# First conditioning weights in two column halves, with the compressed keys and values accumulated over the first half's features in between

## The chip, the cores and the metric

The kernel runs on one core of a Trainium2 chip. The metric is the device time of one launch in microseconds (us). A core has TensorE (PE, matrix products, whose loads of the stationary operand are shown as PEld), VectorE (DVE), ScalarE (ACT), GpSimd (POOL) and SyncE (SP, which here only issues transfers), each with an instruction stream of its own. They meet by semaphores. Transfers run on 16 DMA engines.

## The reference, cut to what matters

A decoder trunk of two layers over 512 tokens of 1024 features, in f32. What matters here is how the first layer begins:

```python
cond = jax.nn.silu(c)                          # (1, 1024)
ada = cond @ ada_w[0] + ada_b[0]               # ada_w[0]: 1024 x 6144
sh_a, sc_a, g_a, sh_f, sc_f, g_f = jnp.split(ada, 6, axis=-1)
h = x * (1.0 + sc_a[:, None, :]) + sh_a[:, None, :]
proj = h @ w_in                                # queries, kc, vc, ksl, vsl, kw, vw, gates
```

Each product of `h` sums over all 1024 features, so it needs every column of `sh_a` and `sc_a`. `kc` and `vc` (256 columns each) are what the compressed branch of the sparse attention works on. Attention, a mixture of experts, a second layer with sliding-window attention and a second mixture follow; the change doesn't touch them.

## The kernel before, in words

`T` = 512 tokens lie in 4 tiles of 128 rows (`NT`), `D` = 1024 features in 8 blocks of 128 (`KD`). `PART` = 2048 are the columns of `sh_a` and `sc_a`, the first third of layer 0's conditioning. Weights come into a ring of three slots and a fourth one (`KTV`); `items` says which slot a matrix takes, `landed` counts what has arrived in a slot. SP issues its transfers in program order, and a wait in its stream holds up all that stand behind it.

The kernel's eight PSUM banks are handed out by `plan(name, engines, banks)`: each letter is a job, a bank that PE fills and that ACT ("A") or DVE ("D") evacuates. Without a list of banks a job takes the next of banks 0 to 3 in a round robin (`turns`). `wait_bank` makes PE wait until the last job on the same bank has been evacuated; `wait_evacuated` waits for the jobs of a name; `product` counts filled banks.

The order on PE is written out by hand (`@block.tensor`, from line 966): three transposes per feature block of x for the blocks 0 to 2 (`turn("hT0", ...)`), then three blocks of the compressed bias table (`bias_compressed`, 96 small bf16 products each), then `cond @ ada_w` in three chunks of 3, 3 and 2 feature blocks (`first_ada`), with the fourth bias block behind the first chunk and two position transposes behind the second. `ada_rows_of` makes four products of 512 columns for each feature block, with a stationary operand 32 wide (`cond32`, only its first column filled), each in its own strip of 32 partitions of one bank (`row`, bank 7). An f32 product is two matmul instructions with a load each. DVE adds the bias rows `BB[:, 0, :]` (`store_bias`, line 1647); PE turns the four rows into columns (job `ada0`, 4 products with 4 moving columns); DVE copies them to `adaC` (line 1692). PE makes the remaining 23 transposes of x, and ACT (line 1431) and DVE (line 1698) evacuate each feature block of x, modulated by its column pair, into `HT`. Then `by_columns` computes kcvc in four quarters of 128 columns, each over 8 feature blocks in its own bank, evacuated by ACT with `split_halves` (line 1448, four instructions); ksvs and kwvw follow in the same manner (lines 1038 to 1045 in part).

Beside this, DVE accumulates the rest of the conditioning in "late pieces" of 128 rows and 1024 columns (`late_piece`, lines 1668 and 1671), 16 to a row; SP brings them with `pieces(first, last)` into five buffers, each of which waits until DVE is done with its last content. `reduce_rows` sums a finished row over the partitions on PE, behind ksvs, behind the hidden products, and behind the compressed values. POOL starts the transfer of the bias table (`toeplitz_rows`) once kcvc has landed.

SP's order before: `c`, the bucket table, x, chunk 0 (3 MB), the bias rows, chunk 1 (3 MB), chunk 2 (2 MB), kcvc (2 MB), a late piece, ksvs once chunk 0 has been used, more pieces, kwvw once the last chunk has been used.

## Time and profile before

| | us |
|---|---|
| three runs | 1102.18, 1099.94, 1102.91; median 1102.18 |
| the profiled execution | 1103.3 |
| its span on the core | 1101.6, at a mean granted TensorE clock of 0.927 |

The profile is of one execution. Its times count from the start of the span. Busy time of PE is that of matmuls whose ends are modelled. "PEclk" is the granted clock of TensorE, 1.00 being full speed and 0.50 half of it. A bracket such as [1.08 <-DVE WORK L1647] says how long an engine was idle before the instruction and what ended it; "issue" is that nothing the profile shows ended it. L12 is line 12 of the kernel. L903 and L930 are lines of helpers (`mm`, `turn`) and cover many uses, so the tiles tell them apart: `ring,WORK` are the conditioning sums, `ident,WORK` their columns, `HT,KTV` kcvc, `HT,ring` ksvs.

### The profile page before, as it was taken

How to read it: one execution, taken by the hardware profiler on the slowest of the kernel's cores; microseconds unless marked ns; L12 is line 12 of the kernel's file. 1: busy time of each engine (PE TensorE's matmuls, PEld its weight loads, DVE VectorE, ACT ScalarE, POOL GpSimd, SP SyncE). 2: the span in 40 equal slices, each digit the busy share in tenths (PEclk: the TensorE clock that was granted, in tenths of full speed). 3: DMA queues.
4: the chain of work that ended last, by engine and by line, in shares of the span. 5: the costliest groups of instructions: out<-in, count | busy, mean ns of one | idle time of the engine just before them, and what ended most of it. 6: DMA issues, size and time to landing. Idle time of an engine off the chain costs nothing.

```text
span 1101.6 us, 16166 instructions
## 1 busy us (share of the span) xinstructions
PE 940.4 (85%) x6205; PEld 469.7 (43%) x6205; DVE 510.6 (46%) x1301; ACT 288.1 (26%) x818; POOL 232.5 (21%) x316
## 2 busy tenths in 40 slices
PE   6999997989898889839999938999989829999940
PEld 4446763545555544413333307445544413333310
DVE  1245733575658634462334236444434462333327
ACT  1122213454445620211121104244530211112100
POOL 4100011343334520021111111054540010211101
PEclk9999998999899999959999978999999959999985
DMA  8999963345523044355899645020253274899742
GB/s 323 406 370 367 355 254 104 107 135 194 208 96 97 1 171 174 126 215 211 333 419 403 260 179 206 11 85 21 89 206 146 103 273 166 333 413 403 299 160 105
DMA packets 65741, 234.81 MB, mean 213 GB/s; under 512 B 7959, under 2 KB 22383, under 8 KB 51163
## 3 DMA queue, kind: packets, MB, share of 16 engines
q1 hardware_dynamic: 56540, 210.29, 50.3%
q0 software_dynamic: 9120, 23.43, 5.7%
q8 instruction: 52, 0.85, 0.3%
q14 instruction: 29, 0.24, 0.1%
HBM read 223.10 MB, written 25.27 MB: 225 GB/s over the span
## 4 chain that ended last, share of the span: by engine, by line
PE 80%; DVE 10%; issue 3%; DMA 3%; ACT 2%; POOL 1%; POOLq 0%; SPq 0%; DVEq 0%; ACTq 0%
PE ps L903 71%; PE ps L1098 4%; PE ps L1259 2%; DVE X L2038 1%; DVE WORK L1765 1%; DMA O<-answers 1%; PE ps L1166 1%; PE ps L1297 1%; DMA WORK<-tokens,slot_rows 1%; DMA X<-in_x 1%; ACT WORK L1514 1%; DVE stats L2043 1%; DMA answers<-WORK,slot_rows 1%; ACT HT L1555 1%; PE ps L930 0%
## 5 line engine op out<-in xcount | busy, mean ns | idle before, releaser
L903 PE MATMUL ps<-ring,HT 128*32 128x512 f32 (+2 forms) x1856 | 292.9, 589 | 7.8 <-DVE HT L1992 5.5
L903 PE MATMUL ps<-HT,ring 128*128 128x512 f32 x320 | 152.8, 615 | 4.7 <-ACT G L1502 3.1
L903 PEld LDWEIGHTS ps<-ring,HT 128*32 128x32 f32 (+1 forms) x1856 | 92.7, 117 | 117.0 <-issue 108.1
L1514 ACT ACTIVATE WORK<-WORK,mins 128x128 f32<-128x128 f32 (+5 forms) x192 | 101.2, 528 | 135.6 <-DVE mins L1765 135.5
L903 PE MATMUL ps<-ring,O 128*128 128x512 f32 (+1 forms) x288 | 118.9, 572 | 0.7 <-ACT O L1539 0.7
L805 POOL TENSOR_SCALAR WORK<-WORK,small,GT 128x128 f32<-128x128 f32 (+3 forms) x128 | 83.0, 658 | 147.8 <-DVE small L1773 147.7
L903 PE MATMUL ps<-KTV,HT 128*32 128x512 f32 x576 | 88.7, 612 | 6.2 <-ACT HT L1555 6.2
L903 PEld LDWEIGHTS ps<-HT,ring 128*128 128x128 f32 x320 | 57.3, 192 | 77.3 <-issue 74.2
L1098 PE MATMUL ps<-ident,WORK 128*128 128x128 f32 x432 | 67.0, 284 | 21.8 <-ACT G L1526 15.9
L903 PEld LDWEIGHTS ps<-ring,O 128*128 128x128 f32 x288 | 55.9, 206 | 60.1 <-issue 59.2
L2002 DVE TENSOR_TENSOR WORK<-WORK,ps 128x256 f32<-128x256 f32 x24 | 10.1, 421 | 150.1 <-issue 85.9
L1098 PEld LDWEIGHTS ps<-ident,WORK 128*128 128x128 f32 x432 | 50.4, 144 | 68.3 <-issue 38.1
L903 PE MATMUL ps<-KTV,XT 64*128 64x256 f32 (+3 forms) x384 | 74.7, 467 | 2.4 <-DVE mins L1765 2.4
L821 POOL DMA_INDIRECT answers<-WORK,slot_rows x24 | 27.4, 1141 | 233.9 <-DVE WORK L2012 233.9
L1780 DVE COPY G<-ps 128x128 f32<-128x128 f32 (+3 forms) x96 | 43.3, 451 | 70.9 <-PE ps L1098 70.9
L1765 DVE CUSTOM_DVE_ANT_0 WORK<-ps,WORK 128x128 f32<-128x128 f32 (+3 forms) x128 | 57.5, 486 | 39.3 <-PE ps L903 39.2
L807 POOL TENSOR_SCALAR WORK<-WORK,small 128x256 f32<-128x256 f32 (+1 forms) x64 | 53.1, 842 | 84.9 <-DVE small L1773 84.9
L903 PE MATMUL ps<-G,KTV 128*64 128x128 f32 x864 | 70.3, 291 | 0.0
L2012 DVE SCALAR_TENSOR_TENSOR WORK<-ps,HT,G 128x512 f32<-128x512 f32 x48 | 33.8, 746 | 57.5 <-PE ps L903 57.5
L903 PEld LDWEIGHTS ps<-G,KTV 128*64 128x64 f32 x864 | 48.0, 141 | 19.4 <-issue 18.5
L1555 ACT ACTIVATE HT<-ps,adaC 128x128 f32<-128x128 f32 x104 | 38.9, 457 | 55.6 <-PE ps L1259 55.6
L1575 ACT ACTIVATE WORK<-ps 128x256 f32<-128x256 f32 x24 | 9.2, 383 | 167.5 <-PE ps L903 167.5
(234 smaller groups left out, 1043.8 us busy)
## 6 DMA issues: line engine op xcount, KB each, us to landing
ring<-in_ada_w SPq DMA_DIRECT2D x80, 512.0 KB, 5.6
ring<-in_moe_w_gate SPq DMA_DIRECT2D x24, 1024.0 KB, 9.1
ring<-in_moe_w_up SPq DMA_DIRECT2D x24, 1024.0 KB, 11.2
ring<-in_moe_w_down SPq DMA_DIRECT2D x24, 1024.0 KB, 9.7
KTV<-in_moe_w_gate SPq DMA_DIRECT2D x8, 1024.0 KB, 8.8
KTV<-in_moe_w_up SPq DMA_DIRECT2D x8, 1024.0 KB, 11.5
KTV<-in_moe_w_down SPq DMA_DIRECT2D x8, 1024.0 KB, 11.8
ring<-in_ada_w SPq DMA_DIRECT2D x2, 3072.0 KB, 18.1
```

The costliest lines, as they stand in the source:

```text
L805: ins = nc.gpsimd.tensor_scalar(p, p, inverse[:, u % 4, a:a + 1], GT[:, i, g:g + 1], ALU.mult, ALU.mult)
L807: ins = nc.gpsimd.tensor_scalar(p, p, inverse[:, u % 4, a:a + 1], None, ALU.mult)
L821: return nc.gpsimd.indirect_dma_start(answers[layer], bass.IndirectOffsetOnAxis(ap=rows, axis=0), src, None, bounds_check=2 * T - 1, oob_i ...
L903: return nc.tensor.matmul(out, lhsT, rhs, start=start, stop=stop)
L1098: last = nc.tensor.transpose(ps[4 + a][:, k * P:(k + 1) * P], LP[:, u % 4, a, k * P:(k + 1) * P], ident[:, :])
L1166: last = nc.tensor.transpose(bank(j)[:, k * P:(k + 1) * P], X[:, i, cols[4 * h + k]], ident[:, :])
L1259: last = nc.tensor.transpose(ps[banks[k // 4]][:, (k % 4) * P:(k % 4 + 1) * P], src[:, k::KD], ident[:, :])
L1514: last = nc.scalar.activation(p, p, ACT.Exp, scale=-1.0, bias=mins_of[:, u % 4, a:a + 1], accum_out=sums_of[:, u % 4, a:a + 1])
L1555: last = nc.scalar.activation(dst[:, k0 + k, :], src[:, k * P:(k + 1) * P], ACT.Identity, bias=adaC[:, layer, 2, k0 + k:k0 + k + 1], scale ...
L1765: last = nc.vector.tensor_tensor_reduce(LP[:, u % 4, a, 0:ext], ps[u % 2 * 2 + a][:, 0:ext], B[:, pair % 2, a, full - ext:full], 1.0, sink ...
L1780: nc.vector.tensor_copy(PT[:, v % 2, 1, 0:ext], ps[5][:, 0:ext]).then_inc(S["ptb"], 1)
L2012: last = nc.vector.scalar_tensor_tensor(Y[:, r % 2, h * 512:(h + 1) * 512], ps[6 + h][:, :], by_slot[:, r, 3:4], G[:, layer, 1, h * 512:(h ...
```

## The change

- The conditioning weights come as four items instead of three: column halves 0 and 1 of both the shift and the scale, each in two parts of 4 feature blocks (`ada00`, `ada01`, `ada10`, `ada11`, 2 MB each as two transfers). A row of a transfer is 512 columns, where it was 2048. The last one shares a slot with `ada01`, and SP waits for the sums of the first half before it issues it.
- kcvc comes as two transfers, the first four feature blocks ahead of `ada10`, the others behind `ada11`.
- `first_sums` sums one half: even feature blocks go to strips 0 and 1 of the bank, odd ones to strips 2 and 3, so four strips work at a time, as before. `first_columns` then adds the two strips of each value, by two accumulating products with 2 moving columns for each of 4 column blocks.
- The order on PE is: sums and columns of half 0, transposes of x for blocks 0 to 3, two quarters of kcvc over features 0 to 511, bias block 3, position transposes, sums of half 1, transposes for blocks 4 to 6, the third quarter over features 0 to 511, columns of half 1, the last transposes, the fourth quarter over features 0 to 511, and then all four quarters over the other features.
- kcvc's four jobs hold banks 0 to 3 by list, and most new jobs have banks by list; ksvs goes on in the round robin.
- `plus` gets a fourth column, `BB` a fourth block of rows, with memsets on POOL; DVE and ACT follow the new order.

```diff
-        plan("biasc", "AAAA")
-        plan("pos", "AA")
-        plan("row", "D", [7])
-        plan("ada0", "D")
+        plan("biasc", "AAA")
+        plan("half0", "D", [7])
+        plan("cols0", "D", [2])
         plan("hT0", "ADA", [4, 5, 6])
-        plan("hT0b", "DADAD")
-        plan("kcvc", "AAAA")
+        plan("hT3", "D", [3])
+        plan("last_biasc", "A", [4])
+        plan("pos", "AA", [5, 6])
+        plan("half1", "D", [7])
+        plan("cols1", "D", [7])
+        plan("hT4", "ADA", [4, 5, 6])
+        plan("hT7", "D", [7])
+        plan("kcvc", "AAAA", [0, 1, 2, 3])
         plan("ksvs", "AAAAAA")
...
-        for name, n in (("ada0", 0), ("ada1", 1), ("ada2", 2), ("kcvc", 3), ("ksvs", 0), ("kwvw", 2), ("w1k", 1), ("w1v", 0),
...
+        for name, n in (("ada00", 0), ("ada01", 1), ("ada10", 2), ("ada11", 1), ("kcvc", 3), ("ksvs", 0), ("kwvw", 2), ("w1k", 1), ("w1v", 0),
...
+        def ada_part(half, part):
+            return slot(f"ada{half}{part}")[:, 0:4096].rearrange("p (k r n) -> p k r n", k=4, r=2)
...
-            def ada_item(q, after):
-                k0, n = sum(CHUNK[:q]), CHUNK[q]
-                name = f"ada{q}"
-                load(name, slot(name)[:, 0:n * PART].rearrange("p (k n) -> p k n", k=n),
-                     t["ada_w"][0, k0 * P:(k0 + n) * P, 0:PART].rearrange("(k p) n -> p k n", p=P), after)
+            def ada_item(half, part, after):
+                name = f"ada{half}{part}"
+                rows = t["ada_w"][0, part * 512:(part + 1) * 512, 0:PART]
+                for r in range(2):
+                    if after is not None:
+                        for s, v in after:
+                            sp.wait_ge(s, v)
+                    sp.dma_start(ada_part(half, part)[:, :, r, :],
+                                 rows[:, r * D + half * 512:r * D + half * 512 + 512].rearrange("(k p) n -> p k n", p=P))\
+                        .then_inc(landed[items[name][0]], 16)
...
-            ada_item(0, None)
+            ada_item(0, 0, None)
+            ada_item(0, 1, None)
             sp.wait_ge(prep, 1)
-            bias_rows((0, 0), BB[:, 0, :])
+            for half, c in enumerate((0, 3)):
+                sp.dma_start(BB[0:HD:32, c, :], t["ada_b"][0, 0:PART].rearrange("(r h n) -> r h n", r=2, h=2)[:, half, :])\
+                    .then_inc(bias_in, 16)
             bias_rows(CHUNKS[0], rows_of(0))
             bias_rows(CHUNKS[1], rows_of(1))
-            ada_item(1, None)
-            ada_item(2, None)
-            projection("kcvc", None)
+            kcvc = slot("kcvc")[:, 0:KD * 512].rearrange("p (k n) -> p k n", k=KD)
+            sp.dma_start(kcvc[:, 0:4, :], win[0:512, c0:c0 + 512].rearrange("(k p) n -> p k n", p=P)).then_inc(first_rows, 16)
+            ada_item(1, 0, None)
+            ada_item(1, 1, used(["half0"]))
+            load("kcvc", kcvc[:, 4:KD, :], win[512:D, c0:c0 + 512].rearrange("(k p) n -> p k n", p=P))
             pieces(0, 1)
-            projection("ksvs", [(ada_used, 1)])
-            pieces(1, 3)
-            sp.wait_ge(ada_used, 2)
-            pieces(3, 5)
-            projection("kwvw", used(["row"]))
+            projection("ksvs", None)
+            pieces(1, 5)
+            projection("kwvw", used(["half1"]))
             pieces(5, 12)
-            matrix("w1k", t["cmp_k_w1"][0], None)
+            matrix("w1k", t["cmp_k_w1"][0], used(["half1"]))
             pieces(12, 24)
-            sp.wait_ge(product, stage["ada0"][-1] + 1)
+            sp.wait_ge(product, stage["cols1"][-1] + 1)
             bias_rows(CHUNKS[2], rows_of(2))
             matrix("w1v", t["cmp_v_w1"][0], used(["ksvs"]))
             pieces(24, 42)
...
+            def first_sums(half):
+                j, = stage[f"half{half}"]
+                for part in range(2):
+                    wait_item(pe, f"ada{half}{part}")
+                    for kk in range(4):
+                        k = 4 * part + kk
+                        for r in range(2):
+                            n = 32 * (2 * (k % 2) + r)
+                            last = mm(bank(j)[n:n + 32, :], cond32[:, k, :], ada_part(half, part)[:, kk, r, :], k < 2, k >= KD - 2)
+                last.then_inc(product, 1)
...
+            def first_columns(half):
+                j, = stage[f"cols{half}"]
+                wait_bank(pe, j)
+                wait_evacuated(pe, f"half{half}")
+                for c in range(4):
+                    src = BB[:, 3 * half, c * P:(c + 1) * P]
+                    mm(bank(j)[:, 2 * c:2 * c + 2], src, ident[:, 0:HD:32], True, False)
+                    last = mm(bank(j)[:, 2 * c:2 * c + 2], src, ident[:, HD:P:32], False, True)
+                last.then_inc(product, 1)
...
+            def keys_values_rows(js, half):
+                w = as_matrix("kcvc")
+                for n, j in js:
+                    if half == 0:
+                        wait_bank(pe, j)
+                    for k in range(4 * half, 4 * half + 4):
+                        if n == 0:
+                            of = [*stage["hT0"], *stage["hT3"], *stage["hT4"], *stage["hT7"]][k]
+                            pe.wait_ge(evac[jobs[of]], nth[of])
+                        last = mm(bank(j)[:, :], w[:, k, n * P:(n + 1) * P], HT[:, k, :], k == 0, k == KD - 1)
+                    if half:
+                        last.then_inc(product, 1)
...
-            first_ada(0).then_inc(ada_used, 1)
+            first_sums(0)
+            first_columns(0)
+            turn("hT0", X, 0, NT - 1, NT)
+            turn("hT3", X, 3, 0, NT)
+            pe.wait_ge(first_rows, 16)
+            quarters = list(enumerate(stage["kcvc"]))
+            keys_values_rows(quarters[:2], 0)
             bias_compressed(3)
-            first_ada(1).then_inc(ada_used, 1)
             pe.wait_ge(small_in, 16 * 6)
             for b, j in enumerate(stage["pos"]):
                 wait_bank(pe, j)
                 nc.tensor.transpose(bank(j)[:, 0:CK], pos16[:, b, :], ident[0:CK, 0:CK]).then_inc(product, 1)
-            first_ada(2).then_inc(product, 1)
-            j, = stage["ada0"]
+            j, = stage["half1"]
             wait_bank(pe, j)
-            wait_evacuated(pe, "row")
-            for c in range(4):
-                last = mm(bank(j)[:, 4 * c:4 * c + 4], BB[:, 0, c * P:(c + 1) * P], ident[:, 0:P:32], True, True)
-            last.then_inc(product, 1)
-            turn("hT0", X, 0, NT - 1, NT)
-            turn("hT0b", X, 3, 0, NT)
+            first_sums(1)
+            turn("hT4", X, 4, 0, NT - 1)
+            keys_values_rows(quarters[2:3], 0)
+            first_columns(1)
+            turn("hT4", X, 4, NT - 1, NT)
+            turn("hT7", X, 7, 0, NT)
+            keys_values_rows(quarters[3:], 0)
             wait_item(pe, "kcvc")
-            by_columns(stage["kcvc"], as_matrix("kcvc"), (0, P, 2 * P, 3 * P), HT, [*stage["hT0"], *stage["hT0b"]])
+            keys_values_rows(quarters, 1)
...
-            dve.wait_ge(bias_in, 48)
-            j, = stage["row"]
-            store_bias(None, j, BB[:, 0, :], 2)
-            j, = stage["ada0"]
-            arrived(j)
-            nc.vector.tensor_copy(adaC[:, 0, 0:2, :].rearrange("p r (j c) -> p r j c", c=4),
-                                  bank(j)[:, 0:16].rearrange("p (c r j) -> p r j c", c=4, r=2)).then_inc(evac["D"], 1)
+            dve.wait_ge(bias_in, 64)
+
+            def first_columns(half):
+                j, = stage[f"half{half}"]
+                store_bias(None, j, BB[:, 3 * half, :], 3)
+                j, = stage[f"cols{half}"]
+                arrived(j)
+                nc.vector.tensor_copy(adaC[:, 0, 0:2, 4 * half:4 * half + 4],
+                                      bank(j)[:, 0:8].rearrange("p (c r) -> p r c", r=2)).then_inc(evac["D"], 1)
+                wait_evacuated(dve, f"cols{half}")
...
+            first_columns(0)
             modulated("hT0", 0)
-            modulated("hT0b", 3)
+            modulated("hT3", 3)
+            first_columns(1)
+            modulated("hT4", 4)
+            modulated("hT7", 7)
```

## Rows read from the trace of the kernel before

**Rows 1.** The page's first part, engines: busy us (share of the span) xinstructions.
```profile
PE 940.4 (85%) x6205; PEld 469.7 (43%) x6205; DVE 510.6 (46%) x1301; ACT 288.1 (26%) x818; POOL 232.5 (21%) x316
```
**Rows 2.** Chain of work that ended last, 0 to 110 us: start, duration, what.
```profile
11.82 2.18 PE ps L930 x9
...
19.71 2.33 issue
...
38.81 0.76 DVE WORK L1647
```
**Rows 3.** Timeline of PE, 24 to 75 us: start, duration, operation, tiles, count [idle before].
```profile
24.37 5.35 PE L903 MATMUL ps<-ring,WORK 128*32 128x512 f32 x24
29.65 2.60 PE L903 MATMUL ps<-WORK 33*128 33x16 bf16 x96
32.19 4.26 PE L903 MATMUL ps<-ring,WORK 128*32 128x512 f32 x24
...
36.70 1.93 PE L903 MATMUL ps<-ring,WORK 128*32 128x512 f32 x16
...
40.59 2.77 PE L930 MATMUL ps<-ident,X 128*128 128x128 f32 x23
43.21 27.70 PE L903 MATMUL ps<-HT,KTV 128*128 128x512 f32 x64
```
**Rows 4.** Timeline, the column turns: weight loads and matmuls.
```profile
39.67 0.97 PEld L903 LDWEIGHTS ps<-ident,WORK 128*128 128x128 f32 x8 [1.96 <-issue]
39.70 1.02 PE L903 MATMUL ps<-ident,WORK 128*128 128x4 f32 x8 [1.08 <-DVE WORK L1647]
```
**Rows 5.** Stretches: us, busy and count of PE, PEld, DVE, ACT, POOL, PEclk, DMA, GB/s.
```profile
24.40:29.70 5.30, 5.30 (x27) 1.00 (x26) 0.00 (x0) 0.60 (x1) 0.00 (x0) 1.00 1.01 419
33.50:36.50 3.00, 3.00 (x17) 0.56 (x10) 0.00 (x0) 0.00 (x0) 0.00 (x0) 0.50 1.04 388
43.50:70.50 27.00, 27.00 (x64) 11.96 (x63) 6.80 (x8) 4.82 (x13) 1.76 (x4) 1.00 1.03 402
...
75.00:150.00 75.00, 75.00 (x328) 52.09 (x326) 43.55 (x37) 15.87 (x32) 2.49 (x5) 1.00 0.97 350
150.00:1101.00 951.00, 801.85 (x5308) 384.34 (x5308) 448.72 (x1240) 259.17 (x758) 212.21 (x263) 0.92 0.50 190
```
**Rows 6.** Timeline of ACT, the modulated rows.
```profile
40.99 2.79 ACT L1431 ACTIVATE HT<-ps,adaC 128x512 f32<-128x512 f32 x4 [3.93 <-DVE adaC L1692]
```
**Rows 7.** Timeline: the last evacuation of kcvc, and ksvs on PE.
```profile
70.95 1.55 ACT L1448 ACTIVATE O<-ps 64x256 f32<-64x256 f32 x4 [5.32 <-PE ps L903]
...
70.75 13.90 PE L903 MATMUL ps<-HT,ring 128*128 128x512 f32 x32
```
**Rows 8.** Stretches as in rows 5; landing of kcvc; first request (SP), first use (PE).
```profile
0.00:24.00 24.00, 13.65 (x294) 10.32 (x294) 3.72 (x9) 2.72 (x5) 13.44 (x41) 1.00 0.83 307
0.00:30.00 30.00, 19.65 (x340) 12.00 (x341) 3.72 (x9) 3.32 (x6) 13.44 (x41) 1.00 0.86 331
...
KTV<-in_nsa_w_in SPq DMA_DIRECT2D x1, 2048.0 KB, 32.8
...
7.50 2.48 SPq L481 DMA_DIRECT2D KTV<-in_nsa_w_in  x1
...
2.35 0.41 SPq L508 DMA_DIRECT2D WORK<-in_c  x1
...
3.91 0.24 PE L959 MATMUL ps<-ident,WORK 8*128 8x8 f32 x1 [3.91 <-DMA WORK<-in_c]
```
**Rows 9.** Timeline: late pieces on DVE (69.9: the sixth; 90.9: the seventeenth), reductions on PE.
```profile
69.92 7.57 DVE L1671 SCALAR_TENSOR_TENSOR O<-ring,cond,O 128x1024 f32<-128x1024 f32 x6 [9.42 <-DMA ring<-in_ada_w]
...
90.93 0.75 DVE L1668 TENSOR_SCALAR G<-ring,cond 128x1024 f32<-128x1024 f32 x1
...
98.39 1.06 PE L903 MATMUL ps<-O,first_one 128*32 128x512 f32 x8
...
154.53 1.06 PE L903 MATMUL ps<-O,first_one 128*32 128x512 f32 x8 [0.20 <-DVE O L1671]
```

More of the change, by code:

```diff
@@ L149, in build @@
         routw = w2[:, :, :, :].rearrange("p b m n -> p (b m n)").rearrange("p (k e) -> p k e", k=KD)
-        plus = sb("plus", [P, 3])
+        plus = sb("plus", [P, 4])
         BC = XT[:, 0:NT * NCP * NH].rearrange("p (i n h) -> p i n h", i=NT, n=NCP)
@@ L382, in wait_item @@
         def wait_item(eng, name):
-            s, before = items[name]
-            eng.wait_ge(landed[s], before + 16)
+            s, before, n = items[name]
+            eng.wait_ge(landed[s], before + n)
         x_in, c_in, small_in, oh_in, lncol_in, folded, routw_in = map(
@@ L752, in _ @@
             steps.link(nc.gpsimd.memset(plus[0:HD, 2:3], 0.0))
+            steps.link(nc.gpsimd.memset(plus[:, 3:4], 0.0))
+            steps.link(nc.gpsimd.memset(plus[32:HD, 3:4], 1.0))
             nc.gpsimd.memset(rows_of(2), 0.0)
@@ L968, in bias_compressed @@
             def bias_compressed(i):
-                j = stage["biasc"][i]
+                j = [*stage["biasc"], *stage["last_biasc"]][i]
                 wait_bank(pe, j)
@@ L976, in bias_compressed @@
                 last.then_inc(product, 1)
-            def first_ada(q):
-                j, = stage["row"]
-                wait_item(pe, f"ada{q}")
-                w = slot(f"ada{q}")[:, 0:CHUNK[q] * PART].rearrange("p (k n) -> p k n", k=CHUNK[q])
-                for kk in range(CHUNK[q]):
-                    k = sum(CHUNK[:q]) + kk
-                    last = ada_rows_of(j, cond32[:, k, :], w[:, kk, :], k == 0, k == KD - 1)
-                return last
+            def first_sums(half):
[29 more added lines that the diff above has]
+                        last.then_inc(product, 1)
             pe.wait_ge(table_split, 1)
@@ L1421, in _, with bias_block @@
             nc.scalar.activation(cond[:, :], bank(j)[:, 0:KD], ACT.Silu).then_inc(evac["A"], 1)
+            def bias_block(i, j):
+                copy(BC[:, i, :, :].rearrange("p n h -> p (n h)"), j, bank(j)[:, 0:NCP * NH], -1.0)
             for i, j in mine("biasc"):
-                copy(BC[:, i, :, :].rearrange("p n h -> p (n h)"), j, bank(j)[:, 0:NCP * NH], -1.0)
-            for b, j in mine("pos"):
-                act.wait_ge(pos_zero, 1)
-                copy(pos32[:, b, :, 0], j, bank(j)[:, 0:CK])
+                bias_block(i, j)
             def modulated(name, k0):
@@ L1440, in modulated_tile @@
                 last.then_inc(evac["A"], 1)
-            wait_evacuated(act, "ada0")
+            wait_evacuated(act, "cols0")
             modulated("hT0", 0)
-            modulated("hT0b", 3)
+            (_, j), = mine("last_biasc")
+            bias_block(3, j)
+            for b, j in mine("pos"):
+                act.wait_ge(pos_zero, 1)
+                copy(pos32[:, b, :, 0], j, bank(j)[:, 0:CK])
+            wait_evacuated(act, "cols1")
+            modulated("hT4", 4)
             act.wait_ge(pos_zero, 1)
```

17 lines of the change are left out of this document (7 added, 10 removed).

## The prediction

> **What bounds the kernel now.** I read the page first: TensorE (PE) is busy for 85% of the span [rows 1]. That alone doesn't say what the first stage waits for, so I went to the chain of work that ended last, up to 110 us [rows 2]. The reader is to see that once the input x has landed and its transposes begin at 11.82 us, every step is PE's, one after the other, but for two holes: 2.33 us without a named releaser at 19.71, and about 1 us around 38.81, in which PE waits for VectorE to evacuate the row sums. No step of the chain past 11.82 is a transfer; the rows left out there are PE's. The timeline of PE names the steps [rows 3]: transposes of x, the compressed bias in tiny bf16 products, the conditioning sums in three chunks (24, 24 and 16 matmuls with 32-wide weights) with the fourth bias block between the first two, the position transposes, the column turns (8 matmuls), the other 23 transposes, and at 43.21 the 64 matmuls of the compressed keys and values (kcvc), up to 70.75, where ksvs follows without a hole.
>
> The transfers run beside this at full load: 7.4 MB have moved by 24 us and 9.9 MB by 30 us (307 and 331 GB/s times the time, with the first 4 us nearly empty) [rows 8], some 0.42 MB a us. But they are ahead of PE. By bytes, OH, x and the first chunk of conditioning weights (0.27, 2.1 and 3.1 MB and 0.25 of small ones) were in by about 20 us and used at 24.37; the second chunk by about 27.5, used at 32.19; the third by about 33, used at 36.70. kcvc landed last before use: 32.8 us after its issue at 7.50, so 40.3, against a first use at 43.21 [rows 3, 8]. So the point of the change, having kcvc begin while half of the conditioning weights is still under way, shortens a wait that this execution does not show. Keys, values and sums are all PE's work, in one order; what they can hide of one another is only DMA time and the hand-offs to VectorE and ScalarE (ACT). The forecast is therefore a count of what PE must do and wait for between 24.37 and the start of ksvs.
>
> **Sums.** Before: 8 blocks of k by 4 strips; after: two halves of 8 by 2. Both are 32 products, 64 matmuls in rounds of four strips, so 16 rounds. What differs is the speed of a round. The third chunk did 4 rounds in 1.93 us, 0.43 us each and a tail of 0.2, with a granted clock of 1.00; the second did 6 in 4.26, and the clock fell to 0.50 in it (33.5 to 36.5) [rows 3, 5]. The first chunk took 5.35 for 6 rounds, 0.86 each: twice 0.43, so it ran at the lower level (1.2 GHz against 2.4) though its row says 1.00 [rows 3, 5]. I go by the durations. Speed came back between 29.7 and 32.2, then, after the bias block of 2.60 us of tiny products, it fell, for some 3.4 us. Before, the sums thus lost 6 x 0.43 = 2.6 us to the slow start and about 1.7 us (3.4 halved) after the bias block. After: the first half starts at the same 24.37 and has 8 rounds, the first 6 or 7 of them slow: 6.5 x 0.43 = 2.8 us lost. If the fourth bias block (now between two kcvc quarters and the second half's sums) costs the same 1.7 us again, the sums come to +0.2 us. Bounds: -1.5 (no such fall) to +1 (all 8 slow, and some of the column work behind them).
>
> **Columns.** Before, 4 products with 4 moving columns: 8 matmuls in 1.02 us, with 8 weight loads of a 128x128 tile in 0.97 us [rows 4], so the load sets the time, 0.128 us a pair, however few columns move. After, each half has 4 blocks and two accumulating products in each, 16 matmuls, 32 in all. Extra: 24 x 0.128 = +3.06 us, all on PE's path, since nothing on PE lies beside them. The nearest other rows bound it: the tiny products behind a load of 128 bf16 columns took 2.60/96 = 0.027 us each (24 of them 0.65 us), and the first transposes, twice as long as later ones, 2.18/9 = 0.24 us (5.8 us for 24) [rows 2, 3]. I take 3.06, since the same instruction with the same tile is in the row.
> By the Trainium skill (TensorE: Matmul & The Clock Gate, LDWEIGHTS) a weight load costs its columns over 1.2 GHz, and the number of rows or moving columns doesn't enter. By it the 24 pairs would cost an estimated 2.6 us rather than 3.1, and it speaks against this change: moving columns were halved, loads quadrupled.
>
> **The hand-offs.** Before: 1.08 us of idle PE between the last sum and the columns (VectorE's 0.76 us and both hand-overs) [rows 2, 4]. After: the same once, behind half 0; behind half 1, nine transposes (9 x 0.12 us, from 2.77/23) and a kcvc quarter (8 x 0.43 = 3.4 us, from 27.70/64) cover VectorE's 0.76 [rows 3], so 0. If that cover were gone it would cost 1.1 us. Behind the columns of half 0, PE has only 3 + 4 transposes left (0.85 us) before kcvc's first product; VectorE's copy must end, then ACT's first modulated row. ACT began at 40.99, 0.27 us behind the columns' end (39.70 + 1.02), and four rows took 2.79 us, so the first is done about 1.1 us (0.27 + 0.8) behind them [rows 4, 6]. So +0.25 us. The next rows come faster than PE's 0.86 us a product. Behind the columns of half 1, three transposes (0.36 us) cover the copy, and a kcvc quarter covers the modulation.
>
> **A bank wait that is new.** Before, kcvc took the banks 0 to 3 of the round robin and ksvs began with bank 0, free for 20 us. Now kcvc has banks 0 to 3 by hand, and the round robin counts on from 7, so ksvs begins with bank 3, the bank of kcvc's last quarter. PE must wait until ACT has evacuated it: in the trace, this evacuation (line 1448) runs from 70.95 for 1.55 us, while PE begins ksvs at 70.75 [rows 7]. So ksvs would begin at 72.50 and a hand-over of 0.05 to 0.15 (two of them share 1.08 - 0.76 = 0.32 us around VectorE's evacuation [rows 2, 4]) instead: +1.8 us. Queued behind this wait is all of PE. Bounds 1.6 to 2.2; it can't be below 1.6 unless ACT is early. Later banks repeat the old distances, shifted by 3.
>
> **Everything else at nothing.** GpSimd's memset of the bias rows grows by a third, and two tiny ones are added ahead of `prep`, for which ACT's silu and SP's bias rows wait; both are needed only behind 24.37, when the first sums begin. Bias rows and position rows on ACT and VectorE: beside PE. The late pieces on VectorE now start behind the last modulation, at about 58 us; but piece 5 landed only at 69.9 [rows 9], so their pace is that of the transfers. Reduction of row 0 has 7 us of slack: 16 pieces were done at 91, PE came at 98.39 [rows 9].
>
> **SP's queue.** It now stops ahead of the last quarter of the conditioning weights until the first half's sums are done (30.7 to 31.3 us). Queued behind this wait: second half of kcvc, piece 0, ksvs. What was asked for by then (OH, x, three quarters, half of kcvc, small ones: 0.27 + 2.1 + 6.3 + 1.05 + 0.25) is 9.9 MB, moved by 30 us at the old rate [rows 8]. So the DMA engines stand still for about 1 us plus the way of a new request, 1.5 us (c: issued 2.35, used 3.91 [rows 8]). The last quarter lands at about 38, needed at about 48; kcvc's second half at 41, needed at 60: cost 0. Bound upwards: the DMA engines are full up to 150 us, so 2.5 us are pushed back; PE is late by more than that itself, and at 154.53 it waited 0.20 us for the last early piece, so this shows only beyond the 5 us that PE loses anyway: 0 to 2 us.
> The Trainium skill (DMA: Bandwidth & Descriptors, Anatomy of one DMA) gives a fixed cost of about 2 us per transfer outside its bytes. By it the hole would be an estimated 3 us, still less than PE's delay.
>
> **The sum.** +0.2 sums, +3.06 columns, +0.25 first modulated row, +1.8 bank = +5.3 us at the start of ksvs, 76.1 instead of 70.75. From there PE is busy for all of 75 to 150 us [rows 5], so nothing absorbs it; what is late next, the queries and last pieces, is asked for behind PE's kwvw and moves along. The profiled execution took 1103.3 us (span 1101.6 and 1.7 around it), which gives 1108.6. It lies 1.1 us above the median of the three runs, 1102.2, so I forecast 1107.5 us.
>
> **Rivals.** (1) No fall of the clock: the bias block no longer costs TensorE its speed, because kcvc's dense products stand ahead of it. For it: in the sums at 36.7 and all kcvc the clock stayed at 1.00. Against: before, sums stood ahead of the block too, and it fell. That takes 1.7 us: 1105.8. (2) Not slower, the other side: the hole of 2.33 us at 19.71 ends. It stands in the middle of 96 tiny products, with no semaphore in the code there, while the DMA engines are full [rows 2, 8]; weights now come in rows of 2 KB instead of 8, and if the hole is PE waiting for its own instructions behind these, shorter rows let them through. It decides once more than 2 us of it go and the fall of (1) stays out too: 1107.5 - 2.3 - 1.7 = 1103.5, no change. (3) The DMA hole is worse than its bytes, because 2 KB rows are slower: the stretches in which kcvc and ksvs came, in rows of 2 KB, ran at 388 and 402 GB/s, against 419 before [rows 5]. If the transfers fall behind by over 5 us, PE waits at the first late row: 1110. (4) The rest of the program meets other stretches of the lower clock: a mean clock of 0.92 over the last 951 us [rows 5] is 0.08 x 951 = 76 us of full-speed time lost; a change in that of a twentieth is 4 us either way, 1103.5 or 1111.5. (5) The change doesn't do what it says: were kcvc's first half to wait for its weights, they would have to land later than 35 us; by bytes they are in at 26.
>
> **Chances.** Forecast 0.50 (own range 1105.5 to 1109.5), (1) 0.18, (2) 0.08, (3) 0.08, (4) 0.14 (half of it each way), (5) 0.02. Range for 8 in 10: from 1101.5, which takes in (2) and (4), to 1111. About 0.3% (3.3 us) is what a measurement of this kernel can tell from no change. Slower beyond that, over 1105.5: the forecast, most of (1), (3) and half of (4), 0.68. Faster than 1098.9 would need several of the gains at once, or a wait that this execution doesn't show: 0.08. The same: 0.24.
>
> **What would show it.** Right: columns as two groups of 16 matmuls, about 2.0 us each; PE waiting about 1.8 us for ACT line 1448's like just before ksvs; ksvs at about 76 us; no PE wait for a ring or KTV transfer before it; SP's stop at 31 with a dip in the DMA row. Wrong: ksvs before 73 us, the 2.33 us hole gone or moved, a clock of 1.00 through the second half's sums, or a wait for DMA at the first rows.

## The result, and the profile after

The changed kernel took 1110.4 us (median of 7 runs, 1103.4 to 1110.7) against 1102.9 for the kernel before (7 runs beside them, 1099.9 to 1106.2): a ratio of 1.0050, 95% interval 1.0032 to 1.0067. By the ratio it is slower by about 5.5 us (3.5 to 7.4). The two medians lie further apart, 7.5 us, because four of the seven times lie within 0.3 us of 1110.6. In five more runs its median was 1107.7 and the ratio 1.0044 (1.0026 to 1.0062). The profiled execution took 1107.3 us, its span 1105.4 at a mean clock of 0.926, 3.8 us more than the span before.

The timeline of PE, as in [rows 3], for the changed kernel (L918 is `mm`, L945 `turn`):

```profile
21.86 2.40 PE L918 MATMUL ps<-WORK 33*128 33x16 bf16 x82 [2.15 <-issue]
24.19 4.98 PE L918 MATMUL ps<-ring,WORK 128*32 128x512 f32 x32
30.25 1.92 PE L918 MATMUL ps<-ident,WORK 128*128 128x2 f32 x16 [1.08 <-DVE WORK L1698]
32.03 0.96 PE L945 MATMUL ps<-ident,X 128*128 128x128 f32 x7
33.35 8.80 PE L918 MATMUL ps<-HT,KTV 128*128 128x512 f32 x16 [0.37 <-ACT HT L1476]
42.09 2.57 PE L918 MATMUL ps<-WORK 33*128 33x16 bf16 x96
44.59 0.29 PE L1042 MATMUL ps<-ident,WORK 16*128 16x16 f32 x2
44.81 3.64 PE L918 MATMUL ps<-ring,WORK 128*32 128x512 f32 x32
48.38 1.20 PE L945 MATMUL ps<-ident,X 128*128 128x128 f32 x9
49.42 3.60 PE L918 MATMUL ps<-HT,KTV 128*128 128x512 f32 x8
52.86 1.84 PE L918 MATMUL ps<-ident,WORK 128*128 128x2 f32 x16
54.56 1.05 PE L945 MATMUL ps<-ident,X 128*128 128x128 f32 x7
55.45 17.33 PE L918 MATMUL ps<-HT,KTV 128*128 128x512 f32 x40
74.52 13.97 PE L918 MATMUL ps<-HT,ring 128*128 128x512 f32 x32 [1.73 <-ACT O L1499]
```

The reader sees each new cost in its place. The columns are two groups of 1.92 and 1.84 us, where one of 1.02 stood [rows 4]. PE waits 0.37 us for ACT's first modulated row. Ahead of ksvs it waits 1.73 us for ACT's evacuation of kcvc's last quarter (74.52), where it went on without a hole [rows 7]. No line names a transfer. ksvs begins at 74.52 instead of 70.75 us, 3.77 later, and the span is 3.8 longer. In between stand the queries of the first group; the first line is of the kernel before, the second of the changed one:

```profile
156.60 13.97 PE L903 MATMUL ps<-HT,ring 128*128 128x512 f32 x32 [1.01 <-ACT G L1482]
160.06 13.97 PE L918 MATMUL ps<-HT,ring 128*128 128x512 f32 x32 [1.04 <-ACT G L1533]
```

They begin 3.46 us later, so 0.3 us were given back, of which 0.20 are the wait that only the kernel before has ahead of its last early row [rows 9]. In all but one of the other traces below, 85.4 to 85.6 us passed from ksvs to these queries (here 85.85 and 85.54). Behind them the two kernels took 945.0 and 945.3 us; in the other traces it was 943.3 to 946.0. That the span grew by so nearly what ksvs was late is thus in part chance.

The same stretches as in [rows 5], with PEclk, DMA share and GB/s at the end of a row:

```profile
24.40:29.70 5.30, 4.77 (x32) 0.95 (x24) 0.35 (x1) 0.49 (x1) 0.00 (x0) 1.00 1.05 387
30.00:33.00 3.00, 2.74 (x23) 2.53 (x23) 0.71 (x3) 0.57 (x1) 0.00 (x0) 1.00 1.05 380
34.00:37.00 3.00, 3.00 (x5) 1.29 (x4) 0.08 (x1) 0.00 (x0) 0.00 (x0) 0.50 1.05 388
```

The clock fell to its lower level not behind the bias block but at about 34 us, behind columns and transposes, in the first two quarters of kcvc: 8.80 us for 16 matmuls that take 7.10 at full speed. And the first sums were faster than before: 32 matmuls in 4.98 us, where 24 had taken 5.35 [rows 3].

### The profile page after: what moved, and what is told of

Read it like the earlier page. It is cut to its first block, busy times and chain, and to the rows that moved or that the text cites. A ratio compares the mean times of both kernels' runs of the same rounds, so it can differ in the third digit from the quotient of the medians.

```text
span 1105.4 us, 16231 instructions
## 1 busy us (share of the span) xinstructions
PE 943.6 (85%) x6229; PEld 472.4 (43%) x6229; DVE 510.5 (46%) x1303; ACT 288.5 (26%) x818; POOL 235.0 (21%) x318
## 4 chain that ended last, share of the span: by engine, by line
PE 80%; DVE 8%; DMA 5%; issue 3%; ACT 2%; POOL 1%; POOLq 0%; SPq 0%; DVEq 0%; ACTq 0%
PE ps L918 71%; PE ps L1143 4%; PE ps L1304 2%; DMA tokens<-X 2%; DVE X L2095 1%; DVE WORK L1822 1%; DMA O<-answers 1%; PE ps L1211 1%; PE ps L1342 1%; DMA WORK<-tokens,slot_rows 1%; DMA X<-in_x 1%; ACT WORK L1565 1%; DVE stats L2100 1%; DMA answers<-WORK,slot_rows 1%; ACT HT L1606 1%
## 5 line engine op out<-in xcount | busy, mean ns | idle before, releaser
L918 PE MATMUL ps<-ring,HT 128*32 128x512 f32 (+2 forms) x1856 | 293.9, 590 | 7.9 <-DVE HT L2049 5.5
L918 PE MATMUL ps<-HT,ring 128*128 128x512 f32 x320 | 153.1, 615 | 6.5 <-ACT G L1553 3.1
L918 PEld LDWEIGHTS ps<-ring,HT 128*32 128x32 f32 (+1 forms) x1856 | 93.3, 117 | 116.7 <-issue 107.9
L918 PE MATMUL ps<-ring,O 128*128 128x512 f32 (+1 forms) x288 | 118.9, 572 | 0.7 <-ACT O L1590 0.7
L918 PE MATMUL ps<-KTV,HT 128*32 128x512 f32 x576 | 89.5, 616 | 6.2 <-ACT HT L1606 6.2
L918 PEld LDWEIGHTS ps<-HT,ring 128*128 128x128 f32 x320 | 57.3, 192 | 79.5 <-issue 76.4
L918 PEld LDWEIGHTS ps<-ring,O 128*128 128x128 f32 x288 | 55.9, 206 | 60.1 <-issue 59.2
L918 PE MATMUL ps<-KTV,XT 64*128 64x256 f32 (+3 forms) x384 | 75.8, 473 | 2.4 <-DVE mins L1822 2.4
L822 POOL TENSOR_SCALAR WORK<-WORK,small 128x256 f32<-128x256 f32 (+1 forms) x64 | 53.3, 845 | 85.4 <-DVE small L1830 85.3
L918 PE MATMUL ps<-G,KTV 128*64 128x128 f32 x864 | 69.2, 287 | 0.0
L918 PEld LDWEIGHTS ps<-G,KTV 128*64 128x64 f32 x864 | 46.9, 138 | 19.4 <-issue 17.9
```

What stands on the lines that cost most here:

```text
L822: ins = nc.gpsimd.tensor_scalar(p, p, inverse[:, u % 4, a:a + 1], None, ALU.mult)
L918: return nc.tensor.matmul(out, lhsT, rhs, start=start, stop=stop)
```

## How the runs are compared

Times of single executions scatter by 5 us and more, so I compare traces in the stretch from the first sums to the first matmul of ksvs, and take out what the lower clock cost. For each group of matmuls that is its duration less that of the same group at full speed (24 sums 2.78 us, 32 sums 3.64, 48 sums 5.36, two quarters 7.10, 23 transposes 2.77, 7 transposes 0.96, columns 1.92 or 1.02). Where slow transposes covered the wait of 0.37 us, that is put back.

| kernel | first sums | ksvs | between | lost to the clock | without it |
|---|---|---|---|---|---|
| before | 24.37 | 70.75 | 46.38 | 4.05 | 42.3 |
| changed | 24.19 | 74.52 | 50.33 | 3.04 | 47.3 |
| changed, again | 24.34 | 75.53 | 51.19 | 4.11 | 47.1 |
| bank freed | 24.14 | 71.56 | 47.42 | 2.02 | 45.4 |
| columns once | 24.41 | 71.34 | 46.93 | 1.43 | 45.5 |
| three mended | 24.27 | 72.41 | 48.14 | 5.88 | 42.3 |
| not interleaved | 25.29 | 76.76 | 51.47 | 4.38 | 47.1 |
| quarter not loaded | 24.24 | 76.81 | 52.57 | 5.49 | 47.1 |
| near table last | 24.03 | 74.69 | 50.66 | 3.36 | 47.3 |
| near table first | 23.95 | 74.49 | 50.54 | 3.26 | 47.3 |
| before, with the bank | 24.95 | 72.05 | 47.10 | 2.98 | 44.1 |
| before, fewer loads | 23.77 | 70.19 | 46.42 | 4.24 | 42.2 |
| before, bias in the gap | 24.46 | 71.26 | 46.80 | 4.23 | 42.6, of it 1.6 a wait for a transfer |

Without the clock the change costs 47.2 (the mean of its two traces) - 42.3 = 4.9 us here. The columns (+2.74), the bank (+1.73) and the modulated row (+0.37) make 4.84.

## The experiments

**The changed kernel again** (no edit).

> The changed kernel itself once more, for a second trace. The seven times of it lie in two groups, four within 1110.4 to 1110.7 and three from 1103.4 to 1107.3, while the profiled one was 1107.3. Theory (first stage): ksvs on TensorE begins at 74.5 us again, give or take 1.7 us for where the clock falls, and what the times differ by arises behind 150 us. Rival (transfers): ksvs begins later than 76.5 us in this trace, behind a wait for conditioning weights or kcvc that the first trace did not have.

Five runs, 1106.2 to 1109.9, ratio 1.0044. In its trace the first sums took 6.43 us and the transposes 1.74, and ksvs began at 75.53. The theory's bounds held for ksvs, and no transfer was waited for. The other time lay in the clock: 4.1 us lost instead of 3.0. Where the times near 1110.6 come from it can't say: this execution took 1106.9 us, the first one 1107.3.

**The bank freed.**

```diff
+        next(turns)
         plan("ksvs", "AAAAAA")
```

> One turn of the round robin is skipped ahead of ksvs, so that ksvs begins with bank 0 and not with the bank of kcvc's last quarter. Theory: the 1.73 us that TensorE waits for ScalarE ahead of ksvs go, ksvs begins at about 72.8 instead of 74.5, and the time falls by 1.7 us against the changed kernel, ratio to before about 1.002 to 1.003. Rival (transfers are late and hide behind that wait): TensorE waits for ksvs's weights or a late piece instead, and ksvs begins at 74 us or later.

```profile
54.39 17.33 PE L919 MATMUL ps<-HT,KTV 128*128 128x512 f32 x40
71.56 13.90 PE L919 MATMUL ps<-HT,ring 128*128 128x512 f32 x32
```

The wait is gone, and ksvs follows on kcvc. Ratio to before 1.0032 (1.0021 to 1.0044), down from 1.0050 and 1.0044, though the intervals overlap; it is the trace that shows the gain. ksvs began 3.0 us earlier, 1.9 of it without the clock, against 1.7 expected.

**The columns with one product a block.**

```diff
-                    mm(bank(j)[:, 2 * c:2 * c + 2], src, ident[:, 0:HD:32], True, False)
-                    last = mm(bank(j)[:, 2 * c:2 * c + 2], src, ident[:, HD:P:32], False, True)
+                    last = mm(bank(j)[:, 2 * c:2 * c + 2], src, pairs[:, :], True, True)
...
+            link(nc.vector.tensor_tensor(pairs[:, :], ident[:, 0:HD:32], ident[:, HD:P:32], ALU.add))
```

> The columns of each half are made with one product a block against a constant pair of columns that adds the two strips (ones in rows 0 and 64, and in rows 32 and 96), instead of two accumulating products: 8 matmuls a half instead of 16. Theory: the load sets the time, so each group falls from 1.9 to about 1.0 us, and ksvs begins 1.8 us earlier, at about 72.7. Rival: the second product of a pair is hidden or cheap (the tiny bf16 products take 0.027 us each), and ksvs moves by under 0.5 us.

```profile
30.56 1.02 PE L919 MATMUL ps<-pairs,WORK 128*128 128x2 f32 x8 [1.08 <-DVE WORK L1698]
...
50.58 0.95 PE L919 MATMUL ps<-pairs,WORK 128*128 128x2 f32 x8
```

Half the pairs, half the time: 1.97 us for both groups instead of 3.76. Eight matmuls with 2 moving columns take 1.02 us, as did eight with 4 [rows 4], so the load sets the price. The ratio was 1.0028 (1.0009 to 1.0047), but the profiled span didn't gain (1105.8). ksvs began 3.2 us earlier (71.34), and the trace shows where that went:

```profile
149.65 7.48 DVE L1722 SCALAR_TENSOR_TENSOR O<-ring,cond,O 128x1024 f32<-128x1024 f32 x6 [10.38 <-DMA ring<-in_ada_w]
157.28 1.94 PE L919 MATMUL ps<-O,first_one 128*32 128x512 f32 x8 [2.29 <-DVE O L1722]
160.23 15.78 PE L919 MATMUL ps<-HT,ring 128*128 128x512 f32 x32 [1.01 <-issue]
```

PE waited 2.29 us for the last early row, and then ran the queries at the lower clock in part, 15.78 us for the 32 matmuls that took 13.97 in the kernel before. PE didn't come earlier there than elsewhere: it was ready for that row at 155.0 us, as against 154.3 in the kernel before (a wait of 0.20) and 154.9 with the bank freed (no wait). Late were the last six pieces: DVE stood idle for 10.38 us until 149.65, then took all six in a row, and was done at 157.13, where with the bank freed it was done at 154.24. So the late pieces are a second limit close to PE, which some executions meet and others don't. In this trace POOL's request for the near bias table (131.29) stood ahead of SP's for the six pieces (132.58), and with the bank freed behind it (132.05 and 131.02); that this order made them late is not shown.

**Three parts mended:** both edits above, and the fourth bias block in the hand-off behind the first half's sums.

```diff
             first_sums(0)
+            bias_compressed(3)
             first_columns(0)
...
             keys_values_rows(quarters[:2], 0)
-            bias_compressed(3)
```

> Both of these, and the fourth bias block moved into the hand-off between the first half's sums and its columns, where TensorE stood idle 1.08 us for VectorE. Theory: 74.5 - 1.73 - 1.8 - 1.08 = 69.9 us for the beginning of ksvs (it was 70.75 in the kernel before), plus or minus 1.7 for the clock: the time is within 0.2% of before, 1100.5 to 1104 us. Rival (transfers): with TensorE earlier by 4.6 us it comes to wait for the last quarter of the conditioning weights or for kcvc's second half, and ksvs begins at 72 us or later.

Twelve runs, median 1102.6, ratio 1.0001 (0.9985 to 1.0018): the loss of the change is gone. Without the clock it takes 42.3 us, as the kernel before does. ksvs began at 72.41 and not at 69.9, outside the 1.7 either way that I had allowed, and by that number the rival would be right. But PE waited for no transfer up to ksvs; 5.9 us were lost to the clock in this trace, where the changed kernel's first trace had lost 3.0.

**The interleaving undone,** with the change's transfers, halves and columns.

```diff
-            pe.wait_ge(first_rows, 16)
...
-            keys_values_rows(quarters[:2], 0)
...
-            keys_values_rows(quarters[2:3], 0)
...
-            keys_values_rows(quarters[3:], 0)
+            pe.wait_ge(first_rows, 16)
+            keys_values_rows(quarters, 0)
             wait_item(pe, "kcvc")
             keys_values_rows(quarters, 1)
```

> The changed kernel with the interleaving undone: same transfers, halves and columns, but all quarters of kcvc come behind all sums and columns, none between. Theory: TensorE does the same work in another order, so ksvs begins within 1.7 us (where the clock falls) of 74.5, and the interleaving itself is worth nothing, because no transfer was waited for. One hand-off more is open, that behind the second half's sums, which only nine transposes cover: +0.2 us, and +0.8 for the modulated rows. Rival (interleaving hides something): ksvs begins at 77 us or later, behind a wait for weights.

47.1 us without the clock, as with the interleaving. ksvs began at 76.76, 2.2 us later than in the changed kernel, of which 1.1 lie ahead of the first sums and 1.3 in the clock; that is outside the 1.7 I had given, though PE waited for no transfer, which was the rival's reason. Ratio 1.0063 (1.0047 to 1.0079). The interleaving hides nothing, since nothing was there to hide, and costs nothing itself. My two additions (1.0 us more) were not there: the extra hand-off is not seen in the timeline.

**The last quarter not loaded.**

```diff
-            ada_item(1, 1, used(["half0"]))
...
-            projection("ksvs", None)
+            projection("ksvs", used(["half0"]))
...
-                    wait_item(pe, f"ada{half}{part}")
+                    name = f"ada{half}{min(part, 1 - half)}"
+                    wait_item(pe, name)
...
-                            last = mm(bank(j)[n:n + 32, :], cond32[:, k, :], ada_part(half, part)[:, kk, r, :], k < 2, k >= KD - 2)
+                            last = mm(bank(j)[n:n + 32, :], cond32[:, k, :], ada_part(half, min(part, 1 - half))[:, kk, r, :], k < 2, k >= KD - 2)
```

> The changed kernel without the 2 MB of the last quarter of the conditioning weights and SP's wait ahead of it; the second half's sums read the third quarter's slot twice. It leaves out part of the conditioning and 2 MB of transfers. Theory: up to ksvs no transfer is waited for, so ksvs begins at 74.5 us as before, plus or minus 1.7. Behind it the late pieces come some 5 us earlier, so TensorE never waits for the last early piece at 155 us, and the slow group near 1110 of the changed kernel's times is missing. Rival (the stop of SP's queue costs time in the first stage): ksvs begins at 72 us or earlier.

47.1 us without the clock: the transfer of 2 MB and SP's stop ahead of it cost the first stage nothing. ksvs began at 76.81, 2.3 us later than in the first trace and outside the 1.7 either way, because the clock cost 5.5 us. Median 1107.1, ratio 1.0045 (1.0026 to 1.0065). The last part of the theory missed: one run still took 1110.8. And the profiled execution took 1109.4 without a wait at the last early row, so such a wait isn't needed for a slow one.

**The near bias table last, and first.** The first moves POOL's request, the second makes SP wait for it:

```diff
-            toeplitz_rows(scratch_near, bias_near, 2 * WINDOW, 384, toeplitz_near)
...
             store_rows(2)
+            toeplitz_rows(scratch_near, bias_near, 2 * WINDOW, 384, toeplitz_near)
```

```diff
             toeplitz_rows(scratch_near, bias_near, 2 * WINDOW, 384, toeplitz_near)
+            pool.sem_inc(near_asked, 1)
...
                 if layer == 0:
+                    sp.wait_ge(near_asked, 1)
                     pieces(42, EARLY)
```

> The changed kernel with POOL's request for the near bias table (issued when kwvw is done, at 135 us, together with SP's last six early late-pieces, and needed only in layer 1) put behind the last row's store at about 161 us. New theory: the two requests race. Where the table goes first, the six pieces land late, TensorE waits 2 us or more for them ahead of reduce_rows(2) and then runs the queries slowly; this makes the group of times near 1110. With the table out of the way the six pieces always come first: the median falls to 1105.5 to 1107.5 and no time lies above 1109. Rival (the groups come from where TensorE's clock falls in the rest of the program): times up to 1110.5 as before, median 1107.5 to 1110.

> The same race forced the other way in the changed kernel: SP holds its last six early pieces until POOL has issued the near bias table. New theory: VectorE stands idle for over 8 us and then does six pieces in a row, TensorE waits 1 to 3 us for the last of them ahead of reduce_rows(2) at about 158 us, the queries take 14 to 16 us, and the median rises to 1109 to 1111. Rival (the order is of no account): VectorE takes the pieces one by one from 142 us as in the changed kernel's trace, no wait of TensorE there, median 1107 to 1108.

With the table last, the times ran from 1105.3 to 1110.1 (median 1108.3, ratio 1.0054, 1.0037 to 1.0071); with the table first from 1107.7 to 1110.2 (ratio 1.0063, 1.0047 to 1.0079). In neither trace did PE wait at the last early row. With the table last, DVE was done with the six pieces at 150.5 us, well ahead of PE, and still one run took 1110.1; so this theory of the slow group falls. The other edit is the weaker test: the first piece (134.11) and the table (134.22) were asked for at nearly the same time, DVE stood idle 7.7 us and was done at 157.55, and PE came for the row at 157.9. The rival, the clock in the rest of the program, is left standing and not shown. For it: of the changed kernel's seven runs the fastest, 1103.4 us, had the highest mean clock, 0.932, and the four near 1110.6 had 0.922 to 0.926. Against it: the profiled one, 1107.3 us, had 0.926 too.

**Before, with the bank wait alone.**

```diff
+        for _ in range(3):
+            next(turns)
         plan("ksvs", "AAAAAA")
```

> The kernel before with one part of the change alone: the round robin is moved on by three ahead of ksvs, so that ksvs begins with the bank of kcvc's last quarter. Theory: TensorE waits about 1.75 us for ScalarE's evacuation at line 1448, and ksvs begins that much later, counted from the first sums and without what the clock costs (42.3 us in the kernel before, so 44.1). Rival (the wait falls on other slack): no wait is seen, or ksvs's later jobs catch up by kwvw.

```profile
72.05 13.54 PE L905 MATMUL ps<-HT,ring 128*128 128x512 f32 x31 [1.73 <-ACT O L1450]
```

The same 1.73 us, now in the kernel before. 44.1 against 42.3 without the clock, ratio 1.0012 (1.0000 to 1.0025), 1.3 us. That the bank wait makes ksvs late is shown; in the whole time the interval just reaches no change.

**Before, with 5 MB fewer loads.**

```diff
-            ada_item(1, None)
-            ada_item(2, None)
...
-            projection("ksvs", [(ada_used, 1)])
+            projection("ksvs", used(["row"]))
...
-                wait_item(pe, f"ada{q}")
-                w = slot(f"ada{q}")[:, 0:CHUNK[q] * PART].rearrange("p (k n) -> p k n", k=CHUNK[q])
+                wait_item(pe, "ada0")
+                w = slot("ada0")[:, 0:CHUNK[q] * PART].rearrange("p (k n) -> p k n", k=CHUNK[q])
```

> The kernel before without the transfers of the second and third chunk of the conditioning weights (5 MB); all sums read the first chunk. It leaves out part of the conditioning and its transfers. Theory: nothing ahead of ksvs waits for a transfer in the kernel before, so from the first sums to ksvs it takes the same 42.3 us without what the clock costs. Rival (the change was right that kcvc waits for its weights): ksvs begins 2 us earlier or more.

42.2 us against 42.3 without the clock: in the kernel before, no weight was waited for in this stage, and no order of transfers could have made it shorter. The whole came out at 0.9985 (0.9971 to 0.9999), 1.6 us, of which the trace shows 0.6 ahead of the first sums.

**Before, with the bias block in the hand-off.**

```diff
-            bias_compressed(3)
             first_ada(1).then_inc(ada_used, 1)
...
             first_ada(2).then_inc(product, 1)
+            bias_compressed(3)
```

> The kernel before with its fourth bias block moved into the hand-off between the last sums and the column turns, where TensorE stood idle 1.08 us for VectorE. Nothing of the change is in it. Theory: the idle time goes, 41.2 us from the first sums to ksvs without what the clock costs, and a median 1.1 us below before, 1101.0 to 1101.7, which the interval may not tell from no change. Rival (the clock decides): with the 2.6 us of tiny products next to the column loads the lower clock lies over the transposes and kcvc, as in the kernel with three parts mended, and it gives back 1 to 2 us: no gain.

```profile
32.38 0.29 PE L997 MATMUL ps<-ident,WORK 16*128 16x16 f32 x2
34.30 1.92 PE L904 MATMUL ps<-ring,WORK 128*32 128x512 f32 x16 [1.63 <-DMA ring<-in_ada_w]
36.16 2.57 PE L904 MATMUL ps<-WORK 33*128 33x16 bf16 x96
38.66 1.06 PE L904 MATMUL ps<-ident,WORK 128*128 128x4 f32 x8
39.57 4.38 PE L931 MATMUL ps<-ident,X 128*128 128x128 f32 x23
```

The 1.08 us of idle time ahead of the columns are gone, but with the bias block moved back and the first 48 sums in 7.98 us, PE is ready for the third chunk at 32.67 us, 4 us sooner than before [rows 3], and waits 1.63 us for it. The gain turned into a wait for a transfer, and the transposes took 4.38 us, at the lower clock in part, instead of 2.77. Median 1104.6, ratio 1.0018 (1.0002 to 1.0033): the theory of 1101.0 to 1101.7 missed, and its rival had only the clock. The wait also measures how near the transfers are: the third chunk was there at 34.30 us (by bytes the prediction had it at about 33), which the kernel before uses at 36.70; if it comes as early there, its spare time is some 2.4 us. No version that computes the whole beat the kernel before.

**The queue empty at the hole.**

```diff
-            ada_item(0, None)
+            ada_item(0, [(product, stage["biasc"][2] + 1)])
```

> The kernel before with SP holding the first conditioning weights, and all behind them, until the third bias block is done, so that only x and small requests move while TensorE goes through the bias blocks. It is slower by design: TensorE must wait some 8 us for the first sums. Theory of the forecast's second rival: the hole of 2.0 to 2.9 us in the middle of the third bias block, at 19.7 us, comes from transfers that fill the DMA engines, and it falls under 0.5 us here. Rival: it has nothing to do with them and stays at 2 us or more.

```profile
13.91 8.01 PE L903 MATMUL ps<-WORK 33*128 33x16 bf16 x288
32.45 5.35 PE L903 MATMUL ps<-ring,WORK 128*32 128x512 f32 x24 [10.53 <-DMA ring<-in_ada_w]
```

All 288 tiny products ran through in 8.01 us: no hole. In the 13 other traces there was one of 1.75 to 2.93 us in the third bias block, as at 19.71 [rows 2]. The stretch from 14 to 22 us, and the packets of the DMA queue that is named "instruction", first in the kernel before (19.7 to 22.1 us), then here (14 to 17 us):

```profile
14.00:22.00 8.00, 5.71 (x207) 5.61 (x206) 0.00 (x0) 1.19 (x2) 1.01 (x3) 1.00 1.01 357
q8 instruction: 1, 0.02, 2.3%
...
14.00:22.00 8.00, 7.91 (x288) 7.82 (x288) 0.00 (x0) 1.24 (x3) 0.89 (x2) 1.00 0.11 14
q8 instruction: 1, 0.02, 2.7%
```

With 14 GB/s instead of 357 the hole is gone, in one execution. The queue of instructions says more: between 8 and 22 us it moved one packet of 0.02 MB in each of the 13 traces with a hole, at 19.0 to 20.6 us, and TensorE went on 2.2 to 2.6 us behind it every time. Here that packet moved at 16.3 us, ahead of the place of the hole. So the hole is most likely PE waiting for its own instructions, which come late among full DMA engines; which engine a packet is for, the view doesn't name.

## Why the prediction was right, and where it was not

The forecast was 1107.5 us, slower, for the reason that came true: there was no wait for weights to shorten, and TensorE got more to do and one more engine to wait for. The measured median, 1110.4, lies 2.9 us above it: inside the range for 8 in 10, to 1111, but outside the forecast's own, 1105.5 to 1109.5. The five later runs, with 1107.7, lie inside both. The added time fits better than its parts: +5.3 us forecast, 5.5 and 4.9 by the two ratios, while ksvs was 3.77 late in the profiled execution and 4.9 without the clock. One sign that the prediction had named as wrong came: the clock was at 1.00 through the second half's sums, which belongs to the step that failed. Point by point:

- **No transfer bounds the stage.** Shown by the kernel before with 5 MB fewer (42.2 against 42.3) and the changed kernel without its last quarter (47.1 against 47.1 to 47.3).
- **Columns, +3.06.** Measured +2.74 (1.92 + 1.84 - 1.02). Over the 32 matmuls the pair costs 0.117 us, not 0.128: the group of 16 took 1.92 us and that of eight 1.02, so eight more pairs add 0.90, and some 0.12 counts once for a group. By the Trainium skill (TensorE: Matmul & The Clock Gate, LDWEIGHTS) a load takes its columns over 1.2 GHz, 0.107 us for 128. The 0.117 lie about as far above that as my row lay above them; that moving columns don't enter agrees with 1.02 us for eight matmuls with 2 as with 4.
- **Bank wait, +1.8.** Measured 1.73, and 1.73 again in the kernel before with that part alone.
- **Modulated row, +0.25.** Measured 0.37. **Hand-off of half 1, 0.** No idle time ahead of its columns.
- **Sums, +0.2.** This step failed. In the profiled execution the sums took 8.62 us instead of 11.54, and the clock cost 1.7 us elsewhere, in kcvc: -1.2 in all. I had the first 6.5 rounds slow; they gave 4.98 us for all 8, so some 3. And I had the fall behind the bias block, because it was there in the one trace I had. Of the five traces in the change's order (changed, again, quarter not loaded, near table last and first) the fall came at the columns, the transposes or the first quarters of kcvc in four, and in the second half's sums in one (5.34 us, near table last). The loss ran from 3.0 to 5.5 us in these five, and from 3.0 to 4.2 in the table's three traces in the order of before: a scatter of every run, in which these traces tell no cost of the change. The sum should have left it out.
- **SP's stop.** I had the DMA engines stand still for 2.5 us, about 1 and the way of a request, 1.5. In the profiled execution they didn't (380 GB/s from 30 to 33 us). Two things differ from what I had: the first sums ended at 29.2 us and not at 30.7 to 31.3, so SP went on sooner, and the bytes moved more slowly (387 GB/s from 24.4 to 29.7 us, not 419 [rows 5]), so the work lasted longer. In the second trace, where the first sums ended at 30.77, there was a dip:

```profile
30.00:33.00 3.00, 1.92 (x19) 1.18 (x11) 0.75 (x1) 0.00 (x0) 0.00 (x0) 1.00 0.73 209
```

  It is worth some 1.4 us of transfers (an estimate from 209 GB/s over 3 us, against 387). Neither cost PE anything, as said.
- **Carried to the end.** +3.77 us at ksvs, +3.46 at the queries, +3.8 in the span. That nothing absorbs it held up to the queries, but for 0.3 us. The last step owes something to chance, as the part behind them scatters by 2.7 us from trace to trace.
- **Rivals.** (1), no fall of the clock in the second half's sums, came true in four of the five traces, but its 1.7 us weren't saved: the clock had fallen earlier. With the bank freed and with the columns once it didn't fall behind the first sums at all. (2): the hole does depend on the transfers, as the empty queue shows, but rows of 2 KB left it at 2.15 us. (3), transfers fallen behind, showed once, with the columns mended, and there only at the last six pieces; that short rows did it isn't shown. (4): single runs of one kernel spread by more than the change costs (1103.4 to 1110.7); that this comes from the clock in the rest of the program isn't shown.

What stays open is why four of the first seven runs lie within 0.3 us of 1110.6. No trace is of one of them. The nearest, 1109.4 us with the last quarter not loaded, had lost 5.5 us to the clock in the first stage, 2.5 more than the first trace of the changed kernel.

## What to carry to other kernels

Before weights are split or reordered so that work can start sooner, look for the wait: if the chain of waits has no transfer in it, the split has only costs. When jobs with a fixed buffer are put in among jobs that take turns, look at which buffer the turn has reached; here it made one engine wait for the youngest job. And a product that only adds two rows should be one product against a constant with two ones, since the load is what is paid.

## What the runs showed of the hardware that I had not expected

- TensorE's lower clock cost this stage 1.4 to 5.9 us, and 3.0 to 5.5 in five traces with the same order of instructions up to there. A comparison of single traces needs it taken out.
- The granted clock reads 1.00 up to 31 us in every trace, though the first sums ran at half speed in part (24 matmuls in 5.35 us, then 16 in 1.93; with 5 MB fewer to move it was the same, 5.32 us). Durations are to be trusted there, not that column.
- With full DMA engines TensorE stood still for 1.75 to 2.93 us in the midst of products that wait for nothing, in 13 traces, and went on 2.2 to 2.6 us behind a packet of the instruction queue. With nearly empty ones (one trace, 14 GB/s) it didn't stand still.
